# Attention on one core: TensorE takes two steps of a unit together, scores ahead of side products, then both value products

**Profiler page.** How to read it: one execution, slowest core, us unless ns; L and a number is a source line. 1 busy time by engine, 2 the same in 40 slices (tenths; PEclk the granted TensorE clock), 3 DMA queues, 4 the chain that set the end, 5 groups by cost and what they waited for, 6 DMA issues and landing times. The chain is left out here.

```text
span 3532.3 us, 55537 instructions
## 1 busy us (share of the span) xinstructions
PE 3373.9 (96%) x18952; PEld 2898.1 (82%) x18952; DVE 2318.2 (66%) x4885; ACT 1801.4 (51%) x3062; POOL 1190.2 (34%) x1961
## 2 busy tenths in 40 slices
PE   6999889899999999999998997999999999999998
PEld 6999777788888888888787785888888788888876
DVE  9899576667777677667843546665645666665364
ACT  4443356777877887886773333333323433333232
POOL 4343244554443333323220234332301435332031
PEclk9999899999999999999999998999999999999999
DMA  4345310000000000000000554322234532332444
GB/s 167 117 165 163 92 33 18 24 20 19 18 17 15 12 18 10 15 7 7 10 28 28 165 161 148 131 72 96 78 133 168 191 99 84 104 111 84 141 142 170
DMA packets 189764, 289.61 MB, mean 82 GB/s; under 512 B 33459, under 2 KB 129843, under 8 KB 189491
## 3 DMA queue, kind: packets, MB, share of 16 engines
q1 hardware_dynamic: 187412, 285.64, 24.7%
q10 hardware_dynamic: 2080, 0.52, 0.1%
HBM read 211.15 MB, written 74.97 MB: 81 GB/s over the span
## 5 line engine op out<-in xcount | busy, mean ns | idle before, releaser
L1832 ACT ACTIVATE shared<-a_ps_st 128x512 f32<-128x512 f32 x716 | 452.3, 636 | 258.8 <-PE a_ps_st L1720 155.0
L2947 PE MATMUL f_ps<-f_x_four,f_w_hi 128*128 128x512 f32 x1408 | 436.7, 391 | 12.7 <-DVE f_w_lo L3085 12.7
L2947 PE MATMUL f_ps<-f_x_three,f_w_hi 128*128 128x512 f32 x1056 | 326.3, 390 | 2.0 <-DVE f_w_lo L3085 2.0
L2947 PEld LDWEIGHTS f_ps<-f_x_four,f_w_hi 128*128 128x128 f32 x1408 | 265.6, 189 | 69.6 <-DVE f_w_lo L3085 14.4
L1744 PEld LDWEIGHTS a_ps_o<-a_vsl,shared 128*128 128x128 f32 x2176 | 286.2, 194 | 19.2
L1744 PEld LDWEIGHTS a_ps_o<-a_dv,shared 128*128 128x128 f32 x2176 | 282.2, 192 | 10.8
L1539 POOL TENSOR_SCALAR a_tk<-a_tk,a_halves 128x1 f32<-128x1 f32 x336 | 105.0, 312 | 534.0 <-ACT a_junk_a L1839 531.6
L1744 PE MATMUL a_ps_o<-a_vsl,shared 128*128 128x65 f32 x2176 | 277.9, 271 | 0.0
L2947 PE MATMUL f_ps<-f_x_four,f_w_lo 128*128 128x512 f32 x704 | 275.0, 391 | 0.0
L1744 PE MATMUL a_ps_o<-a_dv,shared 128*128 128x65 f32 x2176 | 273.8, 269 | 0.0
L2980 PE MATMUL f_ps<-f_w_hi 128*128 128x512 f32 x680 | 265.7, 391 | 4.9 <-DVE f_w_lo L3094 4.8
(11 more groups left out here) (396 smaller groups left out, 8811.7 us busy)
## 6 DMA issues: line engine op xcount, KB each, us to landing
shared<-in_w_down SPq DMA_DIRECT2D x88, 512.0 KB, 3.4
px_raw<-in_x_t SPq DMA_DIRECT2D x48, 512.0 KB, 4.6
shared<-in_w_gate SPq DMA_DIRECT2D x44, 512.0 KB, 5.0
shared<-in_w_up SPq DMA_DIRECT2D x44, 512.0 KB, 4.8
g_scratch<-shared SPq DMA_DIRECT2D x22, 1024.0 KB, 7.5
shared<-g_scratch SPq DMA_DIRECT2D x88, 256.0 KB, 3.4
z_scratch<-p_z SPq DMA_DIRECT2D x16, 768.0 KB, 5.2
o_scratch<-a_oacc SPq DMA_DIRECT2D x32, 256.0 KB, 2.1
```

The lines of the kernel that those rows point to most:

```text
L1832: act.activation(p_t[:, s % PT_RING, :], ps_st[s % ST_BANKS][:, :], ACT.Exp, scale=SCALE).then_inc(exp_done, 1)
L2947: mm = pe.matmul(out[:, :], w[:, j, k * P:(k + 1) * P], x_part(j, x)[:, k], start=(k == 0 and i == 0), stop=(k == 3 and i == 2))
```

**Timings so far.**

| | before |
|---|---|
| median of 3 runs | 3532.1 us |
| the profiled execution, its own time | 3534.09 us |
| its span | 3532.3 us |
| PE busy in the span | 3373.9 us (96%) |
| DVE / ACT / POOL busy | 66% / 51% / 34% |
| exponentials (L1832), 716 | 452.3 us, 636 ns each |
| value products with dv and vsl (L1744) | 4352 instructions, 551.7 us |
| granted TensorE clock, mean | 0.982 |

**Computes.**

```python
def masked_softmax(s, mask):
    s = jnp.where(mask, s.astype(jnp.float32), -jnp.inf)
    m = jnp.max(s, axis=-1, keepdims=True)
    m = jnp.where(jnp.isfinite(m), m, 0.0)
    p = jnp.exp(s - m)
    return p / jnp.maximum(jnp.sum(p, axis=-1, keepdims=True), 1e-30)
...
        s = jnp.einsum('bqhd,bqkd->bqhk', qb, kg) * scale
        p = masked_softmax(s, valid)
        return jnp.einsum('bqhk,bqkd->bqhd', p.astype(vg.dtype), vg)
```

**Change tried.** From step 40 on, two neighbouring steps of the same unit are taken together by TensorE where the second has no fixed side job. The order within such a pair (s, s+1) becomes: the wait for the exponential of s-3, the first part of the side jobs of s, score(s), score(s+1), the rest of the side jobs of s, the wait for the exponential of s-2, the side jobs of s+1, pv(s-3), pv(s-2). Steps that aren't paired keep their order. The lists of ScalarE, VectorE and GpSimd are as before, as are the two score banks, four exponential buffers and four side banks.

```diff
-            self.cuts.append((fixed + a, fixed + b))
+            self.cuts.append((fixed + a, fixed + b, fixed))
...
-            for s in range(S + PV_LAG):
+            def paired(s):
+                return s >= 40 and s + 1 < S and steps[s][0] == steps[s + 1][0] and plan.cuts[s + 1][2] == 0
+
+            s = 0
+            while s < S + PV_LAG:
+                both = (s, s + 1) if paired(s) else (s,)
                 if s >= PV_LAG:
-
                     pe.wait_ge(exp_done, s - PV_LAG + 1)
-                mine = sides[s]
-                n1, n2 = plan.cuts[s]
-                for job in mine[:n1]:
+                n1 = plan.cuts[s][0]
+                for job in sides[s][:n1]:
                     side(job)
-                if s < S:
-                    score(s)
-                for job in mine[n1:n2]:
+                for k in both:
+                    if k < S:
+                        score(k)
+                for job in sides[s][n1:]:
                     side(job)
-                if s >= PV_LAG:
-                    pv(s - PV_LAG)
-                for job in mine[n2:]:
-                    side(job)
+                if len(both) == 2:
+                    pe.wait_ge(exp_done, s - PV_LAG + 2)
+                    n2 = plan.cuts[s + 1][1]
+                    for job in sides[s + 1][:n2]:
+                        side(job)
+                for k in both:
+                    if k >= PV_LAG:
+                        pv(k - PV_LAG)
+                if len(both) == 2:
+                    for job in sides[s + 1][n2:]:
+                        side(job)
+                s += len(both)
```

**Forecast.** TensorE's own instruction stream was taken to bound the attention; 22 us saved on turns less 12 us of new waits gave net 10 us, 3522 us, range 3501 to 3547 us; faster by over 0.2% 0.56, slower by over 0.2% 0.27.

**After the run.** The edit cost 1.1% of the run time.

The changed kernel takes 3572.0 us (median of 4 runs, 3569.9 to 3577.2) where the kernel before takes 3532.0 us in the same comparison: a ratio of 1.0111, 95% interval 1.0099 to 1.0123. It is 40 us slower. The profiled execution took 3570.5 us, at a mean granted TensorE clock of 0.981 (0.982 before).

What follows compares the result with a forecast made beforehand.

Steps and rivals of the forecast that it cites:

- TensorE's own stream bounds the attention, and waits are few: Attention, 700 to 2000 us: TensorE waits 5.4 us over 14 waits for score banks, so gain must come from instruction cost.
- each joined pair saves a turn of 0.09 us, 22 us in all: TensorE's switch from short value products to wide ones costs 0.09 us; one per pair instead of two saves 22 us.
- The count of pairs, 240: Estimate from the program: some 240 pairs among the 676 steps from step 40 on.
- a new wait stands at the second score, and counts make it bite: score(s+1) waits for the exponential of s-1 behind a 1.8 us count: some 40 pairs, 0.3 us each, 12 us given back.
- the hold is harmless by itself: Exponential of s-1 needs the buffer pv(s-5) frees: 1.3 us available against 0.6 us of exponential, enough unless a count precedes.
- the side products go on as before, and the clock too: Side products and TensorE's clock in the attention: the prediction states no change and gives them no term in its sum.

**Why the prediction was wrong.**

The prediction was 3522 us, 10 us faster, as the sum of 22 us saved and 12 us given back. Measured are 40 us slower, 3572.0 against 3532.0 us. With the saving at nothing the sum would have been 3544 us; the other 28 us are waits and low clock that it had too small or not at all.

**Main cause.** Joining the steps saves nothing and makes TensorE wait. With one price fitted for each kind of product, TensorE's work in the attention costs 1413 us before and 1412 us after; what it spends beyond that, waiting or at the low clock, grows from 78 to 116 us. The largest piece, about 15 us, is at the score products, where stops for an exponential rise from 14 (5.4 us) to 47 (29.5 us) between 700 and 2000 us; some 14 us are at side products, index products and transposes, and the longer time at the low clock is an estimated 5 us. Both halves of the change make such waits, and they overlap: with the scores alone joined the kernel loses 32.0 us, with the value products alone joined 26.9 us, with both 40.0 us.

**That TensorE's own stream bounds the attention, and waits are few** was right of the score banks before, 5.4 us, and of those alone: beyond the price of its products TensorE spent 78 us of the attention even then, 47 us of it at full clock. Nor was it a ground for leaving the waits small in the sum, since the change moves just what kept them small.

**That each joined pair saves a turn of 0.09 us, 22 us in all,** was the step that failed. I read 0.32 us for the first wide product behind value products against 0.23 us for others, and took the difference for the price of a turn. It is the tail of the value products, which the distance to the next start (0.81 us for eight) leaves out. Sixteen take 1.70 us, 0.08 us more than twice 0.81. A step with 8 value instructions and 4 wide products takes 1.83 us (median of 79), and a pair with twice as much 3.65 us (median of six), so the saving is nothing where 0.09 us was expected. The Trainium skill, "TensorE: Matmul & The Clock Gate", section "Back-to-back issue gap", says that in a stream of weight loads and matmuls the spacing is set by both together. The trace is in keeping with this: one price for a product together with its load, 0.112 us for a value instruction and 0.231 us for a wide product, fits the undisturbed stretches before and after alike. The count of pairs, 240, was near: the plan has 274.

**That a new wait stands at the second score, and counts make it bite,** was the right mechanism, taken as 40 waits of 0.3 us, 12 us. Stops for exponentials at score products became 33 more and 24 us longer in all, of which about 15 us are time lost between products: the number was near, each was longer than taken. With ScalarE's counts cut to 128 columns the loss falls from 40.0 to 26.6 us, so 13 us of it hang on the counts. The hold by the four buffers does harm where counts are long: ScalarE stood idle 151 us for value products, and a fifth buffer gave back 10 us. That the hold is harmless by itself no run refutes: with the short counts ScalarE stands idle for value products even longer, 252 us, and the stops at the scores are 2.4 us over 3.

**That the side products go on as before, and the clock too,** was not said but assumed, and stood at nothing in the sum. The order puts those of two steps in one row ahead of the value products. One such row in the changed kernel, on TensorE:
```profile
1788.37 1.45 PE L1680 MATMUL a_ps_side<-a_k_t,a_dq 128*128 128x512 f32 x4
1790.02 2.79 PE L1680 MATMUL a_ps_side<-a_k_t,a_dq 128*128 128x512 f32 x5 [0.20 <-DVE a_nmax L1910]
1792.98 0.44 PE L1680 MATMUL a_ps_side<-a_k_t,a_dq 128*128 128x384 f32 x1 [0.17 <-DVE a_nmax L1910]
1793.59 1.30 PE L1680 MATMUL a_ps_side<-a_k_t,a_dq 128*128 128x384 f32 x2 [0.17 <-DVE a_nmax L1910]
1794.69 3.51 PE L1744 MATMUL a_ps_o<-a_vwn,shared 128*128 128x65 f32 x16
1797.95 0.77 PE L1680 MATMUL a_ps_side<-a_k_t,a_dq 128*128 128x512 f32 x1
```
Twelve side products take 6.3 us, most of them at VectorE's 0.61 us each instead of 0.23 us, and the 16 value instructions behind them 3.26 us instead of 1.70 us: the clock had fallen to the lower level (granted clock 0.57 from 1795 to 1805 us). Around this place the changed kernel loses some 6 us.

**What stays open.** With ScalarE's counts cut to 128 columns the joined scores alone still cost 20.5 us and the joined value products alone 6.7 us. In the trace the former lies mostly in stretches with a low clock, and the stops for exponentials are then few (2.4 us between 700 and 2000 us). The time at the low clock, 8 us more than in the old order, is worth some 4 us by itself; what the rest of the 20.5 us is, and whether short waits bring the clock down there or the order of the products itself does, no run separates. Nor was a kernel made in which ScalarE's list, the buffers and the side banks all follow the pairs: with five buffers and the exponentials of a pair first, the stops at scores fell to 11.5 us, but side banks were read later and the kernel took 3571.5 us.

**What to carry to other kernels.**

Price a product by whole stretches of equal content, from one landmark to the same landmark, and not by the distance to the next start beside a change of kind: the distances on the two sides of a boundary share one cost. Where engines with fixed lists meet through a few buffers, joining two steps on one of them moves its demands forward while the others deliver as before; count for each buffer what the second step of the pair needs, what stands ahead of that on the other engine, and whether the pair itself has to free it. An engine that hardly waits in a tuned order has no slack that a new order may assume.

**What the hardware showed that I had not expected.**

How long TensorE's clock is low differs between orders of the same products: 19.7 us of the attention before, 30.6 us in the changed kernel, and 53.2 us where ScalarE's list was put in pairs as well and five buffers were used. In the changed kernel two stretches fell to the lower level that had the full clock before, 690 to 710 us and 1795 to 1805 us (window, its length, busy us of PE, PEld, DVE, ACT, POOL, granted clock, DMA share, GB/s). Before:
```profile
690.00:710.00 20.00, 17.11 (x126) 15.27 (x124) 14.99 (x55) 11.55 (x24) 10.35 (x28) 1.00 0.14 38
1795.00:1805.00 10.00, 10.00 (x74) 8.43 (x73) 2.38 (x8) 9.73 (x14) 3.48 (x10) 1.00 0.00 1
```
After:
```profile
690.00:710.00 20.00, 17.70 (x90) 15.53 (x89) 9.29 (x36) 9.06 (x19) 5.44 (x18) 0.74 0.06 16
...
1795.00:1805.00 10.00, 10.00 (x44) 8.95 (x45) 3.82 (x15) 6.24 (x8) 2.03 (x7) 0.57 0.00 0
```
The same times hold somewhat different work: by the end of the two windows the changed kernel is some 6 and 33 us behind. In the second window TensorE is fully busy by its records both times, but gets through 44 instructions instead of 74. Ahead of the first fall side products had waited 2.1 us twice for ScalarE (until 681.3 and 693.8 us), ahead of the second stood the row of side products at VectorE's pace; that these brought the clock down is an inference, which no run tests. By the length of its products TensorE spent 19.7 us at the lower level in the attention before and 30.6 us after. Wide products start about 0.42 us apart there (1798.53 and 1798.95 us) instead of 0.23 us, so that is an estimated 5 us of the 40.
